# The S5 scan chain of a bidirectional hybrid backbone: VectorE's scan and its products in a PSUM bank instead of SBUF

## The chip, the cores and the metric

The kernel runs on one Trainium2 chip, as one program on all 8 of its cores. Each core has the engines TensorE (PE), VectorE (DVE), ScalarE (ACT), GpSimd (POOL) and SyncE (SP, which only issues DMAs here), a memory SBUF of 128 partitions that all of these reach, and eight banks of PSUM, which PE writes and VectorE and ScalarE read and write. The metric is the time of one execution on the device, in microseconds (us), of the slowest core.

## What is computed

Two layer passes of a diffusion backbone (a context of 256 tokens, and 1024 latent tokens that start from the context's final states). Each layer has a Gated-DeltaNet branch, an S5 branch, gates that merge the two, and a SwiGLU mixer. The part that matters here is the S5 branch: 64 groups of 16 channels with 64 complex states each, scanned over the tokens in both directions.

```python
def s5_direction(u, h0_re, h0_im, a_re, a_im, log_dt, b_re, b_im, c_re, c_im, reverse):
    lam = lax.complex(a_re, a_im)
    a_bar = jnp.exp(lam * dt)
    b_bar = ((a_bar - 1.0) / lam)[..., None] * lax.complex(b_re, b_im)
    bu = complex(einsum('blgp,gnp->blgn', u, real(b_bar)), einsum('blgp,gnp->blgn', u, imag(b_bar)))
    bu = bu.at[:, pos].add(a_bar * lax.complex(h0_re, h0_im))
    _, hs = lax.associative_scan(_scan_combine, (a_seq, bu), reverse=reverse, axis=1)
    y = einsum('blgn,gpn->blgp', real(hs), c_re) - einsum('blgn,gpn->blgp', imag(hs), c_im)
    return y, real(hs[:, pos]), imag(hs[:, pos])
...
y_s = gelu(y_f + y_r + d * u)
```

## The kernel before

Each core owns a window of 192 tokens and all channels. Its program is a row of phases, one after another: norms and modulation, the DeltaNet heads, then `phase_s5`, then `phase_tail` (gates, output projection, mixer). Each phase is written as one instruction stream per engine, in an order fixed by hand; the engines meet through semaphores. The change lies in `phase_s5` alone.

`phase_s5` first multiplies 16 gate tiles on PE (`gates`), and then goes through 16 blocks of 4 groups (`NB` = 16, `GB` = 4; `DG` = 8 rows are 4 groups in 2 directions). The window's 192 tokens are 24 chunks of 8 (`NCW` = 24), so the scan runs over chunks: 25 positions (`POS5`) for each of 8 rows, 200 numbers in each partition. The partitions are the 64 states, once for the real and once for the imaginary part. The complex recurrence is made real by a rotation: chunk inputs are multiplied by cosine and sine tables, the scan then has a real decay, and its result is rotated back.

What the engines do in block b, with the lines of the profile:

- **VectorE** (loop in `_(dve)`): products of the context part of the chunk inputs (`ctx_products`, L2105, four, from PSUM), a copy (L2106) and a sum (L2108); the rotated inputs `g_in` and `g_tmp` out of PSUM (L2114, L2116, two each; L2115 are small copies); the states of block b-1 (`states`, L2066, two additions of `pq` and `p_swapped` into `h_block`); the input weights of block b+2 (`input_tables`, L1718 two products and L2058); the slot states (L2123, L2126); `g_swapped` is added to `g_in` (L2128); a reduction to `edge` (L2130); `join` (L2079, which completes the rows of the convolution kernel); `take_outputs` of block b-2 (L2073, out of PSUM); the first position of `g_in` (L2135); the scan (L2139, `scan_decay` and `g_in` into `g_scan`); and its products with cosine and sine (L2142, two, into the halves of `pq`).
- **POOL**: `scaled_weights` of a block ahead (L1824 to L1830, six), the imaginary half of that block's input weights (`input_weights`, L1718, two into `wt_im`), then `output_weights` of the block behind it (L1847, four, and L1849), which waits until PE has made the outputs of an earlier block (`s_yt`).
- **PE**: `chunk_inputs(b+1)` (L1898, the product that VectorE's next block reads), `turn_outputs(b-2)` (L1923), `kernel_rows(b+1)` (L1885), `turn_weights(b+2)` (L1872, eight transposes of the input weights into `turned`, two PSUM banks), `outputs(b-1)` (L1913, L1917), and then some products of the modulation (L300), which wait for `s_ytc`, ScalarE's copy of the outputs.
- **ScalarE**: swaps of the two halves of the partitions (`swap`, L1981 and L1982: of the slot sums, of `g_tmp`, of `edge`, of `pq`'s second half), `own_inputs` (L2004, L2005), the copy of `turned` into `w` (`weights`, L1970), the copy of the kernel rows (L1977), `signs` (L1996, L1997), the copy of the outputs (`output_rows`, L1989) and the decay of the next scan (L2028).
- **SP**: after `join` it stores the kernel rows (L1752), waits for that, loads them back in another shape (L1759), stores the outputs of an earlier block (L1747), and then loads the weights and the tables (`s_records`) of the block four ahead (L1738, L1730 to L1732).

The lines of VectorE's block around the scan:

```python
into = gd[:, :, 1:]
...
dve.tensor_tensor(into, into, gsw[:, :, :], ALU.add)
...
dve.tensor_tensor(gd[:, :, 0], edge[:, :, 0], edge_swapped[:, :], ALU.add)
...
dve.tensor_tensor_scan(line(gs), line(decay), line(gd), 0.0, ALU.mult, ALU.add)
dve.drain().then_inc(s_scan, 1)
for i in range(2):
    o = dve.tensor_tensor(split(pq[:, i, :, :]), split(gs[:, :, 0:NCW]), field(("cos", "sin")[i], b)[:, :, :, 0:NCW], ALU.mult)
```

All of `g_in`, `g_scan`, `pq` and `h_block` lie in SBUF. PSUM's banks 0 to 3 hold the chunk inputs, bank 4 the kernel rows, banks 5 and 6 the turned weights, bank 7 the outputs.

## Time and profile before

| | us |
|---|---|
| median of the runs | 1415.33 (2 runs, 1413.36 to 1417.3) |
| the profiled execution's own time | 1416.83 |
| its span on the slowest core, core 2 | 1415.2 |
| spans of the other cores | 1392.8 to 1412.5 |

The profile is of one execution, on its slowest core. A busy time counts an instruction from its start to its end, also when it stands still in between because another engine holds what it needs. "Idle before" is the time for which the engine had nothing running ahead of an instruction, with what ended that time. The times of a timeline are microseconds from the span's start. The granted clock is the share of full speed that TensorE was allowed.

### The profile page before, as it was taken

Reading aid. Unit: us, or ns where it says so; the run is one execution under the profiler, and the core shown is the slowest. Engines: PE = TensorE matmul, PEld = TensorE weight load, DVE = VectorE, ACT = ScalarE, POOL = GpSimd, SP = SyncE. Lnnn points to the kernel's source line nnn. Section 1 sums busy time; section 2 is a strip of 40 time slices with the busy share of each in tenths; the row PEclk is TensorE's granted clock in tenths of the full one; section 3 lists DMA queues with packets and bytes.
Section 4 is the critical chain, followed back from the end, with each engine's and each line's share of the span. In section 5 each row is a group of like instructions: output and inputs, shape, how many; then the busy total and the mean of one; then the engine's idle time right before and its main releaser. Section 6 shows DMA issues by size and latency. Waiting matters only on the chain. (4 is left out here: it accounts for less than half of the span.)

```text
span 1415.2 us, 31112 instructions; the slowest of 8 cores (1392.8 to 1415.2 us)
## 1 busy us (share of the span) xinstructions
PE 1059.1 (75%) x10822; PEld 861.9 (61%) x10826; DVE 903.9 (64%) x1996; ACT 583.7 (41%) x1274; POOL 477.4 (34%) x547
## 2 busy tenths in 40 slices
PE   3603988778788788878989948755666567689997
PEld 1202676557556665657666648645656557579996
DVE  5874767565774657565523324789899946556765
ACT  3242354433723364434633123413332326466654
POOL 1593234033131414142233224398788710000000
PEclk9655999799997899789999978756667759889999
DMA  8714130002010120003133328645544427847874
GB/s 237 235 34 148 42 98 16 18 16 75 17 32 16 31 60 17 17 17 88 35 70 68 68 67 239 189 99 132 154 131 138 117 48 212 285 153 237 268 254 145
DMA packets 91113, 152.85 MB, mean 108 GB/s; under 512 B 24400, under 2 KB 60640, under 8 KB 90832
## 3 DMA queue, kind: packets, MB, share of 16 engines
q1 hardware_dynamic: 73408, 144.20, 34.7%
q10 hardware_dynamic: 16896, 5.24, 1.7%
q0 software_dynamic: 656, 1.42, 0.8%
q8 instruction: 90, 1.47, 0.4%
q14 instruction: 63, 0.52, 0.1%
HBM read 136.91 MB, written 13.93 MB: 107 GB/s over the span
## 5 line engine op out<-in xcount | busy, mean ns | idle before, releaser
L284 PE MATMUL bank<-hn,w_pair 128*128 128x396 bf16 (+5 forms) x2112 | 368.1, 325 | 13.4 <-DVE k_ch L1471 6.4
L284 PEld LDWEIGHTS bank<-hn,w_pair 128*128 128x128 bf16 x2112 | 207.8, 103 | 120.8 <-issue 34.5
L260 ACT ACTIVATE w_pair<-w_raw 128x1024 bf16<-128x1024 f32 x156 | 162.9, 1046 | 141.1 <-PE tail_bank L284 33.5
L269 DVE TENSOR_TENSOR w_pair<-w_raw,w_pair 128x1024 bf16<-128x1024 f32 (+1 forms) x113 | 143.8, 1273 | 114.0 <-ACT w_pair L260 111.1
L269 POOL TENSOR_TENSOR w_pair<-w_raw,w_pair 128x1024 bf16<-128x1024 f32 x43 | 91.6, 2130 | 321.5 <-ACT w_pair L260 320.8
L300 PE MATMUL s_banks<-cond_silu,ada_raw 128*128 128x1 f32 x384 | 65.4, 302 | 46.7 <-ACT y_rows L1989 39.7
L300 PEld LDWEIGHTS s_banks<-cond_silu,ada_raw 128*128 128x128 f32 x384 | 64.5, 264 | 50.9 <-issue 50.9
L284 PE MATMUL tail_bank<-hn,w_pair 128*128 128x192 bf16 x1056 | 91.5, 250 | 4.2 <-DVE hn L2366 3.8
L284 PEld LDWEIGHTS tail_bank<-hn,w_pair 128*128 128x128 bf16 x1056 | 88.7, 99 | 7.0 <-issue 6.5
L1471 DVE SCALAR_TENSOR_TENSOR k_ch<-bank,conv_w_t,k_ch 128x128 f32<-128x128 f32 (+1 forms) x256 | 76.3, 352 | 18.8 <-ACT k_ch L1302 12.8
L1898 PE MATMUL s_banks<-u_block,w 128*128 128x137 f32 x256 | 61.9, 433 | 32.8 <-ACT w L1970 30.1
L1406 ACT ACTIVATE u<-bank 128x128 f32<-128x128 f32 x88 | 22.0, 278 | 153.3 <-PE bank L1239 152.2
L1471 DVE SCALAR_TENSOR_TENSOR v_ch<-bank,conv_w_t,v_ch 128x128 f32<-128x128 f32 (+1 forms) x256 | 76.9, 353 | 13.1 <-ACT v_ch L1302 6.0
L1898 PEld LDWEIGHTS s_banks<-u_block,w 128*128 128x128 f32 x256 | 57.9, 327 | 33.7 <-issue 33.6
L284 PE MATMUL s_banks<-hn,w_pair 128*128 128x192 bf16 x384 | 38.3, 267 | 18.4 <-PEq L219 12.1
L1591 DVE SCALAR_TENSOR_TENSOR state_chain<-state_chain,carry,bank 128x128 f32<-128x128 f32 x72 | 22.0, 343 | 44.2 <-PE bank L1257 44.0
L1223 PE MATMUL bank<-state_chain,k_ch 128*128 128x128 f32 x112 | 21.2, 318 | 36.8 <-DVEq L1568 36.8
L284 PEld LDWEIGHTS s_banks<-hn,w_pair 128*128 128x128 bf16 x384 | 36.3, 106 | 19.9 <-issue 19.2
L1847 POOL TENSOR_TENSOR cc<-c_signed,s_records 128x576 f32<-128x576 f32 x32 | 40.7, 1293 | 16.5 <-PE s_banks L1917 16.5
L284 PE MATMUL tail_bank<-acts,w_pair 128*128 128x192 bf16 x528 | 44.7, 246 | 2.0 <-DVE w_pair L269 1.8
L284 PEld LDWEIGHTS tail_bank<-acts,w_pair 128*128 128x128 bf16 x528 | 43.3, 98 | 3.2 <-issue 3.0
L1223 PEld LDWEIGHTS bank<-state_chain,k_ch 128*128 128x128 f32 x112 | 16.7, 211 | 44.7 <-issue 44.5
(391 smaller groups left out, 2257.9 us busy)
## 6 DMA issues: line engine op xcount, KB each, us to landing
w_raw<-in_w_gu SPq DMA_DIRECT2D x44, 512.0 KB, 4.8
w_raw<-in_w_qkvz SPq DMA_DIRECT2D x32, 512.0 KB, 4.0
ada_raw<-in_w_ada SPq DMA_DIRECT2D x24, 512.0 KB, 5.1
ada_raw<-in_w_ada_rows SPq DMA_DIRECT2D x16, 512.0 KB, 6.1
w_raw<-in_w_down SPq DMA_DIRECT2D x16, 512.0 KB, 4.7
u_block<-scratch_u SPq DMA_DIRECT2D x16, 320.0 KB, 4.9
x_t<-in_x SPq DMA_DIRECT2D x8, 560.0 KB, 20.2
scratch_u<-k_ch ACTq DMA_DIRECT2D x16, 272.0 KB, 3.6
```

The costliest lines, as they stand in the source:

```text
L260: act.activation(K.w_pair[:, q % PAIRS, 0, 0:kt, :], K.w_raw[:, q % RAW, 0:kt, :], ACT.Copy).then_inc(K.w_high, 1)
L269: eng.tensor_tensor(K.w_pair[:, q % PAIRS, 1, 0:kt, :], K.w_raw[:, q % RAW, 0:kt, :], K.w_pair[:, q % PAIRS, 0, 0:kt, :], ALU.subtract).th ...
L284: mm = pe.matmul(out, K.w_pair[:, q % PAIRS, w, k, :], x(a, k), start=begin and i == 0, stop=end and i == n - 1)
L300: mm = pe.matmul(out, raw[:, n % raw.shape[1], k, :], K.cond[:, k, 0:1], start=k == 0, stop=k == KT - 1)
L1223: pe.matmul(bank[:, c, 0:C], unit(k_ch[:, par, a], un, k_rev[:, a]), state_of(c, j), start=True, stop=True).then_inc(s.ks, 1)
L1406: act.activation(u[:, c, :], bank[:, c, C:2 * C], ACT.Copy).then_inc(s.u, 1)
L1471: o = dve.scalar_tensor_tensor(out=dst, in0=src, scalar=col, in1=dst, op0=ALU.mult, op1=ALU.add)
L1591: o = dve.scalar_tensor_tensor(out=sv, in0=sv, scalar=K.carry[:, un, PAIR * g + a:PAIR * g + a + 1], in1=bank[:, c, 2 * C:3 * C], op0=ALU. ...
L1847: pool.tensor_tensor(dst[:, rows, :, :], csign[:, b % 2, i, rows, :].unsqueeze(2).to_broadcast(sh), powers.unsqueeze(3).to_broadcast(sh), ...
L1898: mm = pe.matmul(x[:, d, g, :], w1[:, b % 2, n, :], u[:, b % U_RING, g, X_FROM[d]:X_FROM[d] + X5], start=True, stop=True)
```

## The change

`g_in` moves from SBUF into PSUM bank 6, the scan writes over its own input there, and the product with the cosine (`p_re`) goes to the same bank; the product with the sine (`p_im`) stays in SBUF. `g_scan` and `pq` are gone. To free bank 6, the turned weights get one bank instead of two: `turn_weights` and `weights` do their work in two halves of four matrices, and each half of the transposes waits until ScalarE has copied the half before it. The second half of the transposes stands behind `outputs(b-1)` on PE; the first half's copy stands at the end of ScalarE's block b, the second half's where the whole copy stood.

```diff
-        gd, gs = f("g_in", [P, DG, POS5]), f("g_scan", [P, DG, POS5])
-        pq, psw = f("pq", [P, 2, DG, NCW]), f("p_swapped", [P, DG, NCW])
+        p_im, psw = f("p_im", [P, DG, NCW]), f("p_swapped", [P, DG, NCW])
-        turned = bank[:, 5:7, :].rearrange("p b (g c) -> p (b g) c", c=P)
+        turned = bank[:, 5, :].rearrange("p (g c) -> p g c", c=P)
+        gd = bank[:, 6, 0:DG * POS5].rearrange("p (n c) -> p n c", c=POS5)
+        p_re = bank[:, 6, 256:256 + DG * NCW].rearrange("p (n c) -> p n c", c=NCW)
...
-                def turn_weights(b):
+                def turn_weights(b, half):
                     pe.wait_ge(s_wre, b + 1)
-                    if b:
-                        pe.wait_ge(s_w, b)
-                    for n in range(DG):
-                        mm = pe.transpose(turned[:, n, :], flat(wt[0][:, n, :, :]), K.ident[:, :])
+                    if b or half:
+                        pe.wait_ge(s_w, 2 * b + half)
+                    for n in range(GB):
+                        mm = pe.transpose(turned[:, n, :], flat(wt[0][:, half * GB + n, :, :]), K.ident[:, :])
                     mm.then_inc(s_turned, 1)
...
                     if b + 2 < NB:
-                        turn_weights(b + 2)
+                        turn_weights(b + 2, 0)
                     if b:
                         outputs(b - 1)
+                    if b + 2 < NB:
+                        turn_weights(b + 2, 1)
...
-                def weights(b):
-                    act.wait_ge(s_turned, b + 1)
+                def weights(b, half):
+                    act.wait_ge(s_turned, 2 * b + half + 1)
                     if b >= 2:
                         act.wait_ge(s_x, b - 1)
-                    act.activation(w1[:, b % 2, :, :], turned, ACT.Copy).then_inc(s_w, 1)
+                    act.activation(w1[:, b % 2, half * GB:half * GB + GB, :], turned, ACT.Copy).then_inc(s_w, 1)
...
                         own_inputs(b + 1)
-                        weights(b + 1)
+                        weights(b + 1, 1)
...
-                    swap(psw[:, :, :], pq[:, 1, :, :], 1.0).then_inc(s_psw, 1)
+                    swap(psw[:, :, :], p_im[:, :, :], 1.0).then_inc(s_psw, 1)
+                    if b + 2 < NB:
+                        weights(b + 2, 0)
                     if b:
                         output_rows(b - 1)
...
-                        last = dve.tensor_tensor(h[:, rows, :], pq[:, 0, rows, :][:, :, order], psw[:, rows, :][:, :, order], ALU.add)
+                        last = dve.tensor_tensor(h[:, rows, :], p_re[:, rows, :][:, :, order], psw[:, rows, :][:, :, order], ALU.add)
...
-                    dve.tensor_tensor_scan(line(gs), line(decay), line(gd), 0.0, ALU.mult, ALU.add)
+                    dve.tensor_tensor_scan(line(gd), line(decay), line(gd), 0.0, ALU.mult, ALU.add)
                     dve.drain().then_inc(s_scan, 1)
                     for i in range(2):
-                        o = dve.tensor_tensor(split(pq[:, i, :, :]), split(gs[:, :, 0:NCW]), field(("cos", "sin")[i], b)[:, :, :, 0:NCW], ALU.mult)
+                        o = dve.tensor_tensor(split((p_re, p_im)[i][:, :, :]), split(gd[:, :, 0:NCW]), field(("cos", "sin")[i], b)[:, :, :, 0:NCW], ALU.mult)
```

Ahead of the loop, between the gate tiles, both blocks' turns are split in the same way: `turn_weights(0, 0)`, `turn_weights(0, 1)` after the first five gates and `turn_weights(1, 0)`, `turn_weights(1, 1)` after the tenth. On ScalarE `weights(0, 0)` and `weights(0, 1)` stand where `weights(0)` stood, and `weights(1, 0)` is new, after the first `own_inputs`.

TensorE's order in block 1, before. The rows are the chunk inputs (`u_block,w`), the kernel rows (`cc,b_scaled`), the turned weights (`ident,wt_re`), the outputs (`m_block` and `h_block`) and the modulation (`cond_silu`).

```order
L1898 MATMUL s_banks<-u_block,w 128x137 x8
L1885 MATMUL s_banks<-cc,b_scaled 32x128 x8
L1872 MATMUL s_banks<-ident,wt_re 128x128 x8
L1913 MATMUL s_banks<-m_block,u_block 32x128 x4
L1917 MATMUL s_banks<-cc,h_block 32x128 x8
```

And with the change:

```order
L1899 MATMUL s_banks<-u_block,w 128x137 x8
L1886 MATMUL s_banks<-cc,b_scaled 32x128 x8
L1873 MATMUL s_banks<-ident,wt_re 128x128 x4
L1914 MATMUL s_banks<-m_block,u_block 32x128 x4
L1918 MATMUL s_banks<-cc,h_block 32x128 x8
L1873 MATMUL s_banks<-ident,wt_re 128x128 x4
L300 MATMUL s_banks<-cond_silu,ada_raw 128x1 x8
```

Four of the eight transposes now stand behind the outputs and ahead of the modulation.

ScalarE's order from the end of one block to the middle of the next, before; `w<-s_banks` is the copy of the turned weights.

```order
L1981 ACTIVATE p_swapped<-pq 64x192
L1982 ACTIVATE p_swapped<-pq 64x192
L2028 ACTIVATE scan_decay<-s_records 128x8x24
L1981 ACTIVATE slot_swapped<-slot_sums 64x56
L1982 ACTIVATE slot_swapped<-slot_sums 64x56
L2004 ACTIVATE u_block<-u_block,s_d_tp 128x4
L2005 ACTIVATE u_block<-u_block,s_d_tp 128x4
L1970 ACTIVATE w<-s_banks 128x1024
```

And with the change:

```order
L1987 ACTIVATE p_swapped<-p_im 64x192
L1988 ACTIVATE p_swapped<-p_im 64x192
L1976 ACTIVATE w<-s_banks 128x512
L2036 ACTIVATE scan_decay<-s_records 128x8x24
L1987 ACTIVATE slot_swapped<-slot_sums 64x56
L1988 ACTIVATE slot_swapped<-slot_sums 64x56
L2010 ACTIVATE u_block<-u_block,s_d_tp 128x4
L2011 ACTIVATE u_block<-u_block,s_d_tp 128x4
L1976 ACTIVATE w<-s_banks 128x512
```

One copy of 1024 columns has become two of 512, the first of them at the end of the block before.

## Rows read from the trace of the kernel before

**Rows 1.** The page's 40 slices of the span: VectorE.

```profile
DVE  5874767565774657565523324789899946556765
```

**Rows 2.** The windows view: us, busy time (and count) of each engine, clock, DMA.

```profile
966.00:1122.00 156.00, 100.64 (x840) 89.92 (x840) 144.48 (x281) 51.42 (x160) 127.57 (x125) 0.71 0.50 135
```

**Rows 3.** VectorE's `join` (L2079) of blocks 3 and 13 in the timeline.

```profile
965.75 0.48 DVE L2079 SCALAR_TENSOR_TENSOR k_rows<-strip_eye,s_skip,k_rows 128x16 f32<-128x16 f32 x1
...
1121.90 0.23 DVE L2079 SCALAR_TENSOR_TENSOR k_rows<-strip_eye,s_skip,k_rows 128x16 f32<-128x16 f32 x1
```

**Rows 4.** Groups by line, 965.7 to 1121.9: busy us, mean ns | idle before.

```profile
L2142 DVE TENSOR_TENSOR pq<-g_scan,s_records 128x192 f32<-128x192 f32 x20 | 15.5, 817 | 1.2
...
L2066 DVE TENSOR_TENSOR h_block<-pq,p_swapped 128x96 f32<-128x96 f32 x20 | 12.4, 660 | 0.0
L2139 DVE TENSOR_TENSOR_SCAN g_scan<-scan_decay,g_in 128x200 f32<-128x200 f32 x10 | 11.3, 1135 | 1.4
...
L1847 POOL TENSOR_TENSOR cc<-c_signed,s_records 128x576 f32<-128x576 f32 x20 | 24.7, 1253 | 7.9 <-PE s_banks L1917 7.9
...
L1824 POOL TENSOR_TENSOR b_scaled<-bc_block,s_records 128x128 f32<-128x128 f32 x9 | 7.0, 782 | 11.2 <-DMA s_records<-scratch_t 10.9 <-issue 0.3
```

**Rows 5.** Single lines of the program, whole span: ns min/median/max, first and last start.

```profile
L2139 DVE TENSOR_TENSOR_SCAN g_scan<-scan_decay,g_in x16: 573/1266/1282, 911.4 to 1148.3; 128x200 f32<-128x200 f32 x16
...
L2142 DVE TENSOR_TENSOR pq<-g_scan,s_records x32: 348/358/1319, 912.1 to 1149.4; 128x192 f32<-128x192 f32 x32
...
L2066 DVE TENSOR_TENSOR h_block<-pq,p_swapped x32: 244/249/2287, 917.9 to 1150.9; 128x96 f32<-128x96 f32 x32
...
L2116 DVE TENSOR_TENSOR g_tmp<-s_banks,s_records x32: 244/247/250, 906.1 to 1144.1; 128x96 f32<-128x96 f32 x32
L2105 DVE TENSOR_TENSOR ctx_products<-s_banks,s_records x64: 606/611/625, 901.5 to 1140.8; 128x448 f32<-128x448 f32 x64
```

**Rows 6.** The timeline of blocks 6 to 8: start, us, engine, line.

```profile
1014.12 0.48 DVE L2079 SCALAR_TENSOR_TENSOR k_rows<-strip_eye,s_skip,k_rows 128x16 f32<-128x16 f32 x1
...
1016.85 2.67 POOL L1847 TENSOR_TENSOR cc<-c_signed,s_records 128x576 f32<-128x576 f32 x2
1017.44 2.29 DVE L2142 TENSOR_TENSOR pq<-g_scan,s_records 128x192 f32<-128x192 f32 x2
...
1026.01 0.62 POOL L1824 TENSOR_TENSOR b_scaled<-bc_block,s_records 128x128 f32<-128x128 f32 x1 [1.35 <-DMA s_records<-scratch_t]
...
1030.01 2.08 POOL L1718 TENSOR_TENSOR wt_im<-b_scaled,s_records 128x512 f32<-128x512 f32 x2 [0.24 <-issue]
...
1033.71 2.29 POOL L1847 TENSOR_TENSOR cc<-c_signed,s_records 128x576 f32<-128x576 f32 x2 [1.62 <-PE s_banks L1917]
...
1038.39 2.61 POOL L1849 TENSOR_TENSOR cc<-cc,cc_im 128x1152 f32<-128x1152 f32 x1
...
1038.83 2.45 DVE L2066 TENSOR_TENSOR h_block<-pq,p_swapped 128x96 f32<-128x96 f32 x2
...
1041.21 1.71 DVE L1718 TENSOR_TENSOR wt_re<-b_scaled,s_records 128x512 f32<-128x512 f32 x2
...
1046.11 0.84 DVE L2079 SCALAR_TENSOR_TENSOR k_rows<-strip_eye,s_skip,k_rows 128x16 f32<-128x16 f32 x1
```

**Rows 7.** The same timeline: ScalarE's copy of the turned weights, PE's transposes, `take_outputs`.

```profile
1025.06 1.00 ACT L1970 ACTIVATE w<-s_banks 128x1024 f32<-128x1024 f32 x1
...
1030.70 0.26 DVE L2073 COPY y_block<-s_banks 128x96 f32<-128x96 f32 x1 [0.90 <-PE s_banks L1923]
...
1031.46 1.21 PE L1872 MATMUL s_banks<-ident,wt_re 128*128 128x128 f32 x8
```

**Rows 8.** PE's timeline in block 4: the longer modulation and what follows it.

```profile
988.29 6.96 PE L300 MATMUL s_banks<-cond_silu,ada_raw 128*128 128x1 f32 x32 [5.13 <-ACT y_rows L1989]
```

**Rows 9.** Among the gate tiles: ScalarE's `own_inputs`, PE's next gates, a late weight tile.

```profile
876.95 6.12 PE L284 MATMUL s_banks<-hn,w_pair 128*128 128x192 bf16 x72
...
877.09 0.29 ACT L2005 ACTIVATE u_block<-u_block,s_d_tp 128x4 f32<-128x4 f32 x1
...
896.28 1.06 ACT L260 ACTIVATE w_pair<-w_raw 128x1024 bf16<-128x1024 f32 x1 [1.40 <-DMA w_raw<-in_w_br_a]
```

More of the change, by code:

```diff
@@ L1892, in chunk_inputs @@
                     pe.wait_ge(s_first, b + 1)
-                    pe.wait_ge(s_w, b + 1)
+                    pe.wait_ge(s_w, 2 * b + 2)
                     if b:
@@ L1932, in _ @@
                 modulation(0, 1)
-                turn_weights(0)
+                turn_weights(0, 0)
+                turn_weights(0, 1)
                 gates(5, 8)
@@ L1937, in _ @@
                 kernel_rows(0)
-                turn_weights(1)
+                turn_weights(1, 0)
+                turn_weights(1, 1)
                 gates(10, 13)
@@ L1952, in _ @@
                     if b + 2 < NB:
-                        turn_weights(b + 2)
+                        turn_weights(b + 2, 0)
                     if b:
                         outputs(b - 1)
+                    if b + 2 < NB:
+                        turn_weights(b + 2, 1)
+                    if b:
                         if b + 1 < NB:
@@ L2016, in _ @@
                 gates(3, 5)
-                weights(0)
+                weights(0, 0)
+                weights(0, 1)
                 gates(5, 10)
@@ L2020, in _ @@
                 own_inputs(0)
+                weights(1, 0)
                 gates(10, GATES)
@@ L2053, in input_tables @@
                     if b:
-                        dve.wait_ge(s_turned, b)
+                        dve.wait_ge(s_turned, 2 * b)
                     input_weights(dve, b, 0)
```

## The prediction

> **What bounds the kernel now.** I read the page first, then the windows of the S5 phase, the groups by line, the spread of single lines, and last the timeline of VectorE and POOL beside each other. The page's slices show VectorE nearly full in the stretch of the S5 loop (the 899946 in the right half) [rows 1]. In ten whole blocks of that loop VectorE is busy for 144.5 of 156 us, POOL for 127.6, PE for 100.6 [rows 2]. From `join` of block 3 to that of block 13 it is 1121.90 - 965.75 = 156.15 us, so one block takes 15.6 us [rows 3], and VectorE is its bound on the face of it.
>
> But much of this busy time is standing still. The two additions of `states` take 244 ns at best and 660 ns in the mean of the ten blocks, the products `pq` 348 and 817, the scan 573 and 1135 [rows 4, 5]. These three read two tensors from SBUF. VectorE's instructions of the same loop with one input in PSUM never stretch: L2116 stays between 244 and 250 ns in 32 instances, L2105 between 606 and 625 in 64 [rows 5]. Where they stretch, the timeline shows POOL inside an instruction: the first addition starts at 1038.83, and the two end at 1041.28, just behind POOL's long L1849, which runs from 1038.39 to 1041.00 [rows 6]. I read that as a turn-taking: a VectorE instruction with two SBUF inputs waits until POOL's current one is over, and POOL's next waits for it in return (the first two L1847 take 2.67 us beside the `pq` pair, and 2.29 without it [rows 6]).
>
> What stretches on the three edited lines is, in ten blocks, 10 x 0.562 (scan) + 20 x 0.469 (`pq`) + 20 x 0.416 (additions) = 5.6 + 9.4 + 8.3 = 23.3 us, 2.3 a block [rows 4, 5]. This is the most that the edit can take out. The question is how much of it comes back at the next instruction that needs both SBUF inputs.
>
> **The loop that sets a block's length.** One round goes over two blocks. From the end of `join` of block 6 (1014.60) it takes 11.4 us until SP has stored and reloaded the kernel rows and brought the tables that POOL waits for (1026.01); POOL's six scaled weights take 4.0 (to 1030.01) and `wt_im` 2.1 (to 1032.09); it waits 1.6 for PE's outputs (to 1033.71); the five instructions of `output_weights` take 7.3 (to 1041.00). VectorE, which was held by the last of them, goes on with the rest of the addition and the weights of L1718, and ends the `join` of block 8 at 1046.95, 5.95 later. The sum is 32.35 us [rows 6]. The ten blocks have 31.2 for two.
>
> **The change part by part.**
>
> *The scan, its products and L2128 lose their stall.* VectorE comes out of the `pq` pair up to 2.3 us earlier (0.7 of the scan, and 2.29 less twice 0.35 of the pair [rows 5, 6]), and runs freely through L2105, the sum and L2114 to L2116. But then come the additions, now free, and right behind them L1718, both of whose inputs stay in SBUF. If POOL is in L1849 there, L1718 waits for the same end of it. So the gain is kept only as far as L1849 itself ends earlier. I take three pieces for each two blocks. First, the L1847 are no longer stretched by the `pq` pair: 2.67 - 2.29 = 0.4. Second, L1718 starts with the end of L1849 and no longer behind two additions: 0.35 (two of 244 ns, which overlap).
>
> *The halves.* Third, ScalarE's copy ahead of `chunk_inputs` shrinks from 1.00 to about half, so PE starts 0.5 earlier, and `take_outputs`, which waited 0.90 for PE's L1923, comes 0.5 earlier; and only half of the 1.21 us of transposes stands before the outputs, 0.6 more [rows 7]. The outputs come 1.1 us earlier, and POOL's wait for them, 7.9 us in ten blocks [rows 4], shrinks by up to that much a round, as from 1.6 to 0.5 in the round above. The copy of 512 columns at the end of ScalarE's block and PE's second half-turn lie in PE's idle time ahead of the modulation, which is 5.13 us in block 4 [rows 8]; if that cover went they would cost some 0.5 + 0.6 = 1.1 a block. They do so once in these ten blocks, where the modulation has 32 matmuls, 6.96 us, with `chunk_inputs` straight behind it [rows 8]: I charge 1.1 and give that round no gain from PE.
>
> In five rounds: 4 x (0.4 + 0.35 + 1.1) + (0.4 + 0.35 - 1.1) = 7.05 us.
>
> *The other six blocks.* Blocks 0 and 1 wait for their first loads, and POOL, which works ahead, runs out of blocks before the last ones. I give block 2 and blocks 13 to 15 together 2 us, at about the rate of the ten.
>
> *The gate tiles.* PE's second half-turns now wait there for ScalarE. The one for block 1 waits until `own_inputs` has ended (877.38) and the new copy (0.5) is made, and turns for 0.5: 878.4, where PE now goes on with gates at 876.95 [rows 9]. That is 1.4 us; the one for block 0 adds about 0.6. Most of it is caught later, as ScalarE waits 1.40 us for the weight tile of the last gate [rows 9]. I charge 0.7 of 2.0.
>
> *VectorE writing to PSUM.* The trace has no row of it. Reading costs nothing: 96 columns take 247 ns from PSUM and 249 from SBUF in the median [rows 5]. From above, a chain that reads and writes one bank at half the rate would add a second element time: (611 - 247) / (448 - 96) = 1.03 ns a column [rows 5], over 200 columns of scan, 192 of L2128, 192 of L2114 and 192 of the cosine product 0.8 us a block, 13 us in 16. From below, 96 columns at that rate leave 0.15 us of fixed time, and seven instructions could not save more than 1 us a block. Either end lies mostly in the time in which VectorE would stand before L1718 anyway, over 2 us now; only L2128's 0.2 a block lies in the loop. I take 0, since the nearest rows show no difference, and keep -3 to +3.
>
> Here the Trainium skill speaks against the change: VectorE: DVE Perf Modes, section "The TRN2 errata", gives a VectorE instruction a fixed part of 120 cycles from PSUM against 58 from SBUF, at 0.96 GHz. By that, six instructions a block that newly read PSUM would cost 6 x 65 ns = 0.39 us, 6 us in 16 blocks as an estimate from that page, and leave the time near 1413. The two medians above do not show it for 96 columns, and I go by them.
>
> The sum: 7.05 + 2 - 0.7 = 8.35, say 8.4 us. Against the profiled execution's own 1416.8 that is 1408.4; the median of the runs stands 1.5 lower, so the forecast is 1407 us, 0.6% less. What comes behind S5 is another phase, which starts when this one is over and moves with it.
>
> **The rivals.**
>
> *All of it moves on, or the lock stays* (L1718 waits out everything that the scan gave, or one SBUF input beside a PSUM one is enough to be held). For it: L1718 stands right behind the additions. Against it: POOL waited 10.9 us for tables and 7.9 for PE in the ten blocks [rows 4], so it is not full; and L2116 is not held. Time: 1414 to 1416.
>
> *Nothing moves on.* VectorE gets so far ahead that it does L1718 before POOL starts L1849, and the round is cut. POOL's own work is 12.8 us a block [rows 2], so a block could fall by the whole 2.3 us to 13.3: 2.3 x 13 blocks = 30 us, 1385. Against it: VectorE would have to be ahead by all of L1849, 2.6 us, and the L1847 before it hold it as well. It is partly met where phases drift.
>
> *Slower: PE's new wait.* After the outputs PE waits for ScalarE's first half copy, which waits for the sine product and its swap; behind that wait stand the second half-turn, the modulation and `chunk_inputs` of the next block but one, and for these waits VectorE. It decides where the modulation ends later than VectorE's L2116: then each block pays the 1.1 us. With 16 matmuls the modulation is about half of the 6.96 us, and there is room; if I have that wrong by a us or two, 13 blocks pay up to 14 us, and without any gain the time is 1429, slower by 1%. More would take PSUM's upper bound on top.
>
> **How the numbers follow.** Forecast (1400 to 1412) 0.62; all moves on 0.18; nothing moves on, in part or wholly, 0.10; slower 0.10. What a measurement of this kernel can tell from no change is about 2%, 28 us. Only the whole of the second rival gives more than that: 0.05. Of the slower case about 0.02 lies beyond 2% (1444). The rest, 0.93, lies within. The range takes in the first rival, the half of the second that is a partial cut, and the nearer part of the slower one: 1392 to 1419.
>
> **What would show it.** Right: the scan at 573 ns, its products near 350 and the additions near 247 in every block; L1718 stretched in most blocks, to the end of L1849; a block of about 14.9 us; POOL's wait for PE's outputs about halved. Wrong: stretched scans still (the lock stays); L1718 unstretched and blocks near 13.3 (nothing moves on); PE straight from the modulation into `chunk_inputs` in most blocks, with VectorE waiting long before `take_outputs` (the slower rival); a scan clearly above 573 ns with POOL idle (PSUM's price).

## The result and the profile after

The changed kernel takes 1404.5 us in the median (11 runs, 1399.5 to 1407.7) where the kernel before takes 1415.2 (8 runs beside them): a ratio of 0.992, 95% interval 0.9905 to 0.9935, or 11.3 us less. Executions in which the cores of a die took longer at a lower granted clock are left out of all times and ratios (here two of the kernel before, 1467 and 1474 us). The profiled execution of the changed kernel took 1402.8 us; its slowest core is core 7, with a span of 1401.3 us. All rows of "after" are from that core; those of before are from core 2, so I compare patterns and sums and not single instants. In the changed code VectorE's additions are L2076, the input weights L1719 and L2068, `join` L2089, `take_outputs` L2083, the scan L2149 and its products L2152; POOL's scaled weights are L1825 to L1831, its output weights L1848 and L1850.

The stalls on the three edited lines are gone, in every instance. Single lines of after, whole span, ns min/median/max (compare [rows 5]):

```profile
L2149 DVE TENSOR_TENSOR_SCAN s_banks<-scan_decay,s_banks x16: 578/579/579, 913.0 to 1131.8; 128x200 f32<-128x200 f32 x16
...
L2152 DVE TENSOR_TENSOR s_banks<-s_banks,s_records x16: 366/367/367, 913.7 to 1132.5; 128x192 f32<-128x192 f32 x16
...
L2076 DVE TENSOR_TENSOR h_block<-s_banks,p_swapped x32: 250/251/258, 920.0 to 1134.4; 128x96 f32<-128x96 f32 x32
```

The scan's maximum falls from 1282 to 579 ns, the additions' from 2287 to 258. Next, the windows over the ten blocks (us, then busy time and count of PE, weight loads, VectorE, ScalarE, POOL; compare [rows 2]) and the `join` of blocks 3 and 13 in VectorE's timeline ([rows 3]):

```profile
966.00:1109.00 143.00, 103.14 (x839) 92.55 (x840) 135.46 (x279) 51.88 (x168) 117.01 (x125) 0.69 0.54 147
```

```profile
965.36 0.35 DVE L2089 SCALAR_TENSOR_TENSOR k_rows<-strip_eye,s_skip,k_rows 128x16 f32<-128x16 f32 x1
...
1108.87 0.23 DVE L2089 SCALAR_TENSOR_TENSOR k_rows<-strip_eye,s_skip,k_rows 128x16 f32<-128x16 f32 x1
```

Ten blocks now take 143.5 us where they took 156.15: 14.35 a block. That is the slowest core of each profile; in the mean of the eight cores a block went from 15.63 to 14.41 us. VectorE's busy time falls by 9.0 us only. The groups by line tell why; after, ten blocks (busy us, mean ns | idle before), first VectorE's and POOL's, then PE's two waits for the halves:

```profile
L1719 DVE TENSOR_TENSOR wt_re<-b_scaled,s_records 128x512 f32<-128x512 f32 x20 | 30.8, 1578 | 0.0
...
L1848 POOL TENSOR_TENSOR cc<-c_signed,s_records 128x576 f32<-128x576 f32 x20 | 22.9, 1165 | 0.0
...
L2116 DVE COPY slot_states<-h 128x8 f32<-128x8 f32 x10 | 8.9, 888 | 0.0
L1825 POOL TENSOR_TENSOR b_scaled<-bc_block,s_records 128x128 f32<-128x128 f32 x9 | 7.1, 794 | 17.2 <-DMA s_records<-scratch_t 17.2
...
L2149 DVE TENSOR_TENSOR_SCAN s_banks<-scan_decay,s_banks 128x200 f32<-128x200 f32 x10 | 5.8, 579 | 1.4
...
L2076 DVE TENSOR_TENSOR h_block<-s_banks,p_swapped 128x96 f32<-128x96 f32 x20 | 4.2, 252 | 0.0
...
L2152 DVE TENSOR_TENSOR s_banks<-s_banks,s_records 128x192 f32<-128x192 f32 x10 | 3.7, 367 | 1.2
...
L2152 DVE TENSOR_TENSOR p_im<-s_banks,s_records 128x192 f32<-128x192 f32 x10 | 3.5, 348 | 0.0
```

```profile
L1899 PE MATMUL s_banks<-u_block,w 128*128 128x137 f32 x160 | 39.6, 441 | 15.6 <-ACT w L1976 15.6
...
L1873 PE MATMUL s_banks<-ident,wt_re 128*128 128x128 f32 x77 | 15.1, 326 | 20.4 <-ACT w L1976 20.4
```

Before, two of these lines, which the earlier rows did not hold, read so in its ten blocks:

```profile
L1718 DVE TENSOR_TENSOR wt_re<-b_scaled,s_records 128x512 f32<-128x512 f32 x20 | 15.9, 833 | 0.0
...
L2106 DVE COPY slot_states<-h 128x8 f32<-128x8 f32 x10 | 2.6, 258 | 0.0
```

So the edited lines gave up 5.5 (scan, 11.3 to 5.8), 8.3 (products, 15.5 to 7.2) and 8.2 us (additions, 12.4 to 4.2): 22.0 of the 23.3 of the prediction. L1719 took 14.9 of it back (15.9 to 30.8) and a copy of 8 columns 6.3 (2.6 to 8.9), together 21.2. The stall went to the next VectorE instructions that the change had not touched. A fourth line gave up 4.7 us (6.7 to 2.0 in ten blocks) although both of its inputs lie in SBUF before and after: the sum for the first position of `g_in`. Single lines, whole span, before and after:

```profile
L2135 DVE TENSOR_TENSOR g_in<-edge,edge_swapped x16: 164/294/1082, 911.0 to 1148.0; 128x8 f32<-128x8 f32 x16
```

```profile
L2145 DVE TENSOR_TENSOR s_banks<-edge,edge_swapped x16: 161/176/372, 912.7 to 1131.4; 128x8 f32<-128x8 f32 x16
```

In the changed kernel it falls between two of POOL's instructions (in one block from 994.83 to 995.01, with POOL idle from 994.85 to 995.09). And yet the block is 1.26 us shorter, so what sets it is not the sum of VectorE's stalls; I read it as the round over two blocks. POOL no longer waits for PE's outputs ahead of L1848 (7.9 us before, none now), and VectorE waits before `take_outputs` once, for 0.4 us, where its waits of before came to 5.5. In PE's rows the two waits for ScalarE's half copies are large, 36 us in ten blocks (before, PE waited there 20.8 at the chunk inputs and 32.0 ahead of the modulation), but since VectorE waits for PE only those 0.4 us and POOL not at all, they lie beside the path.

One round in after's timeline (start, us, engine, line), from the `join` of block 5 to that of block 7; compare [rows 6]:

```profile
994.12 0.35 DVE L2089 SCALAR_TENSOR_TENSOR k_rows<-strip_eye,s_skip,k_rows 128x16 f32<-128x16 f32 x1
...
1006.20 0.95 POOL L1825 TENSOR_TENSOR b_scaled<-bc_block,s_records 128x128 f32<-128x128 f32 x1 [1.76 <-DMA s_records<-scratch_t]
...
1009.47 2.08 POOL L1719 TENSOR_TENSOR wt_im<-b_scaled,s_records 128x512 f32<-128x512 f32 x2 [0.24 <-issue]
1011.51 2.29 POOL L1848 TENSOR_TENSOR cc<-c_signed,s_records 128x576 f32<-128x576 f32 x2
...
1012.89 0.94 DVE L2116 COPY slot_states<-h 128x8 f32<-128x8 f32 x1
...
1016.19 2.62 POOL L1850 TENSOR_TENSOR cc<-cc,cc_im 128x1152 f32<-128x1152 f32 x1
...
1016.63 0.41 DVE L2076 TENSOR_TENSOR h_block<-s_banks,p_swapped 128x96 f32<-128x96 f32 x2
1016.96 3.00 DVE L1719 TENSOR_TENSOR wt_re<-b_scaled,s_records 128x512 f32<-128x512 f32 x2
...
1022.87 0.35 DVE L2089 SCALAR_TENSOR_TENSOR k_rows<-strip_eye,s_skip,k_rows 128x16 f32<-128x16 f32 x1
```

Read it as the prediction read the round of before: 994.47 is the end of `join`. (The row of 1006.20 says "DMA": those are the tables.) L2116 starts at 1012.89 and ends at 1013.83, with POOL's first two L1848, which end at 1013.80. The additions pass beside L1850 unhindered, and L1719 behind them is held until L1850 ends at 1018.81.

| piece of the round | before, us | after, us | predicted change | measured |
|---|---|---|---|---|
| `join` end to tables | 11.41 | 11.73 | 0 | +0.32 |
| six scaled weights | 4.00 | 3.27 | 0 | -0.73 |
| `wt_im` | 2.08 | 2.04 | 0 | -0.04 |
| POOL's wait for PE's outputs | 1.62 | 0 | -1.1 | -1.62 |
| output weights | 7.29 | 7.30 | -0.4 | 0 |
| L1850's end to `join`'s end | 5.95 | 4.41 | -0.35 | -1.54 |
| sum | 32.35 | 28.75 | -1.85 | -3.6 |

Two blocks in the mean of ten are 31.23 before and 28.70 after.

### The profile page after: what moved, and what is told of

Read it like the earlier page. It is cut to its first block and busy times, and to the rows that moved or that the text cites. A ratio compares the mean times of both kernels' runs of the same rounds, so it can differ in the third digit from the quotient of the medians.

```text
span 1401.3 us, 31194 instructions; the slowest of 8 cores (1385.4 to 1401.3 us)
## 1 busy us (share of the span) xinstructions
PE 1065.4 (76%) x10826; PEld 863.2 (62%) x10826; DVE 891.2 (64%) x1996; ACT 585.8 (42%) x1290; POOL 466.2 (33%) x547
## 3 DMA queue, kind: packets, MB, share of 16 engines
q1 hardware_dynamic: 73408, 144.20, 34.8%
## 5 line engine op out<-in xcount | busy, mean ns | idle before, releaser
L1873 PE MATMUL s_banks<-ident,wt_re 128*128 128x128 f32 x128 | 25.9, 336 | 27.5 <-ACT w L1976 27.5
L1719 DVE TENSOR_TENSOR wt_re<-b_scaled,s_records 128x512 f32<-128x512 f32 x32 | 42.8, 1379 | 3.6 <-POOLq L1832 3.6
```

The lines of the kernel that those rows point to most:

```text
L1719: o = eng.tensor_tensor(wt[i][:, rows, :, :], bs[:, b % BS_RING, i, rows, :].unsqueeze(2).to_broadcast(sh), field(("pa_re", "pa_im")[i], b ...
L1873: mm = pe.transpose(turned[:, n, :], flat(wt[0][:, half * GB + n, :, :]), K.ident[:, :])
```

## The experiments

The theory after the result: the stall moves on to L1719, and what counts is the round over POOL. Its rivals: the halves bring part of the gain; VectorE is the bound; the tables are. Each kernel was run beside the kernel before on its chip. "Block" is a tenth of the time from `join` 3 to `join` 13 on the profiled core.

**The halves alone.** The scan chain back in SBUF; the turned weights still in two halves of one bank.

```diff
+        gd, gs = f("g_in", [P, DG, POS5]), f("g_scan", [P, DG, POS5])
+        pq, psw = f("pq", [P, 2, DG, NCW]), f("p_swapped", [P, DG, NCW])
+        p_re, p_im = pq[:, 0, :, :], pq[:, 1, :, :]
...
-                    dve.tensor_tensor_scan(line(gd), line(decay), line(gd), 0.0, ALU.mult, ALU.add)
+                    dve.tensor_tensor_scan(line(gs), line(decay), line(gd), 0.0, ALU.mult, ALU.add)
```

> Half of the change alone: the weights are turned in two halves of one bank, but g_in, g_scan and both products lie in SBUF as before. Theory A (the gain comes from the scan chain in PSUM, and the halves bring PE's outputs and so POOL's output weights a little earlier): 1411 to 1416 us, blocks near 15.3 us, scan, products and additions stretched as before, and POOL's wait for PE's outputs below the 7.9 us in ten blocks of before. Rival B (the halves carry most of the gain): 1404 to 1409. Rival C (the halves cost, PE's wait for the half copy shows in front of the chunk inputs): 1418 or more.

Measured: ratio 1.0015 (0.9993 to 1.0037), block 15.79. The time, 1418.4 us, lies in the third theory's range, but the kernel before took 1416.2 beside it, so no cost is shown. The group of POOL's first output weights, ten blocks:

```profile
L1848 POOL TENSOR_TENSOR cc<-c_signed,s_records 128x576 f32<-128x576 f32 x20 | 24.9, 1266 | 7.4 <-PE s_banks L1918 7.4
```

POOL waits 7.4 us for PE, about as before (7.9). The halves bring no measurable gain; the 1.1 us a round that I gave them is refuted.

**The cosine product back in SBUF.** The scan stays in PSUM, so only the additions read two SBUF tensors again.

```diff
+        p_re, p_im, psw = f("p_re", [P, DG, NCW]), f("p_im", [P, DG, NCW]), f("p_swapped", [P, DG, NCW])
...
-        p_re = bank[:, 6, 256:256 + DG * NCW].rearrange("p (n c) -> p n c", c=NCW)
```

> As changed, but the product with the cosine goes to SBUF again, so that the two additions of states read two SBUF tensors. Theory A (what a free addition gains, the next instruction L1719 loses at the same end of POOL's L1850): the additions stretch to some 2.4 us a block, L1719 shrinks by as much, blocks 14.4 to 14.8 us, time 1404 to 1410. Rival B (a stall costs what it measures, and 11 us of additions come back): 1413 to 1417.

Measured: ratio 0.9931 (0.9915 to 0.9947), block 14.66. Groups of a stretch of some ten blocks (the first and third with 22 instances):

```profile
L1718 DVE TENSOR_TENSOR wt_re<-b_scaled,s_records 128x512 f32<-128x512 f32 x22 | 23.8, 1120 | 0.0
L1847 POOL TENSOR_TENSOR cc<-c_signed,s_records 128x576 f32<-128x576 f32 x20 | 22.9, 1167 | 0.0
...
L2075 DVE TENSOR_TENSOR h_block<-p_re,p_swapped 128x96 f32<-128x96 f32 x22 | 14.8, 710 | 0.0
```

The additions take the stall again (710 ns for 252), and the input weights behind them have that much less of it (1120 for 1578): it is one stall, handed from line to line. Most of the gain is there without the cosine product in PSUM, and POOL's wait for PE is gone already (in three blocks it waits for VectorE's sum of the input weights in its place, 8.8 us in all). So that wait hung on the scan and its products, not on the additions.

**The cosine product alone in PSUM.** The reverse: additions free, scan and products in SBUF.

```diff
+        gd, gs = f("g_in", [P, DG, POS5]), f("g_scan", [P, DG, POS5])
...
-                    dve.tensor_tensor_scan(line(gd), line(decay), line(gd), 0.0, ALU.mult, ALU.add)
+                    dve.tensor_tensor_scan(line(gs), line(decay), line(gd), 0.0, ALU.mult, ALU.add)
```

> The other part alone: the scan and its input and output lie in SBUF as before, and only the product with the cosine goes to PSUM, so that only the additions of states are freed. Theory A (a free addition hands its stall to L1719): scan and products stretched as before, blocks 15.2 to 15.7 us, 1411 to 1419. Rival B (a stall that goes is a gain): 11 us less than with the halves alone, 1406 to 1409.

Measured: ratio 0.9988 (0.9952 to 1.0024), block 15.51. Groups of its ten blocks:

```profile
L1848 POOL TENSOR_TENSOR cc<-c_signed,s_records 128x576 f32<-128x576 f32 x20 | 24.8, 1261 | 6.2 <-PE s_banks L1918 6.2
...
L2152 DVE TENSOR_TENSOR p_im<-g_scan,s_records 128x192 f32<-128x192 f32 x10 | 11.2, 1123 | 0.0
L2152 DVE TENSOR_TENSOR s_banks<-g_scan,s_records 128x192 f32<-128x192 f32 x10 | 9.3, 933 | 1.2
...
L2076 DVE TENSOR_TENSOR h_block<-s_banks,p_swapped 128x96 f32<-128x96 f32 x20 | 4.1, 247 | 0.0
```

Freed additions by themselves bring no measurable gain: their 8.3 us of stall are gone, the products took 5.0 of it (11.2 + 9.3 for 15.5), and POOL's wait is still 6.2.

**The copy of L2116 on ScalarE**, to give VectorE back what that copy loses.

```diff
+                    act.activation(split(ysum[:, :, SLOTS:SLOTS + 1]), dg(h0, b).unsqueeze(3), ACT.Copy)
...
-                    dve.tensor_copy(split(ysum[:, :, SLOTS:SLOTS + 1]), dg(h0, b).unsqueeze(3))
```

> As changed, but the small copy into slot_states (L2116, 0.95 us a block beside POOL where it needs 0.17) is made by ScalarE. Theory A (VectorE has time to spare before L1719, which then waits longer for the same L1850): blocks stay at 14.4, time 1402 to 1406, L1719 longer by 0.8 us a block. Rival B (VectorE's own instructions set the block): blocks 13.6, 10 us less, 1393 to 1397.

Measured: ratio 0.9892 (0.9861 to 0.9922), block 14.20 (14.38 in the mean of the cores, for 14.41); the interval overlaps the changed kernel's. The group of the input weights:

```profile
L1719 DVE TENSOR_TENSOR wt_re<-b_scaled,s_records 128x512 f32<-128x512 f32 x20 | 34.8, 1783 | 0.0
```

VectorE came earlier and stood longer in L1719, 34.8 for 30.8 us. VectorE has slack; it is not the bound.

**The tables requested a block earlier.**

```diff
+                load_table(4)
...
-                        load_table(b + 4)
+                    if b + 5 < NB:
+                        load_table(b + 5)
```

> As changed, but SP loads the tables (s_records) one block earlier. Theory A (a block's length is set by the round join, tables, POOL's weights, L1850, L1719, join, over two blocks): POOL's idle 1.8 us a block before L1825 goes, blocks 13.4 to 14.1 us, time 1396 to 1401. Rival B (VectorE's own instructions with their stalls set it): blocks stay at 14.4, 1403 to 1406. Rival C (POOL, never idle, holds the other VectorE instructions longer, and gives it back): also 1403 to 1406, but with POOL's idle time gone and L2068 and L2133 stretched.

Measured: ratio 0.99 (0.9864 to 0.9936), block 14.17 (14.12 in the mean of the cores). Groups of two of POOL's scaled weights:

```profile
L1829 POOL TENSOR_TENSOR b_scaled<-bc_block,s_records 128x128 f32<-128x128 f32 x9 | 11.4, 1269 | 0.0
L1828 POOL TENSOR_TENSOR b_tmp<-bc_block,s_records 128x128 f32<-128x128 f32 x9 | 8.1, 905 | 0.0
```

POOL's 17.2 us of waiting for tables fell to 0, and in its place POOL stood still inside instructions that take 0.4 us when free. L1719 fell from 30.8 to 23.8, and the sum of 8 columns that was L2145 took 7.4 for 2.0. The time cannot be told from the changed kernel's. The block became 0.3 us shorter in the mean of the cores, less than the first theory wanted, and block 0 took 14.3 for 11.6 (the added load stands ahead of SP's first store there). So the wait for the tables does not set the block alone: right beneath it lie the turns that POOL and VectorE take at SBUF. The third theory comes nearest, though the two lines that it named did not stretch.

**POOL's subtraction left out.**

```diff
-                    pool.tensor_tensor(now, now, ctmp[:, :, :, :], ALU.subtract).then_inc(s_cc, 1)
+                    pool.drain().then_inc(s_cc, 1)
```

> As changed, but POOL's last step of the output weights (L1850, the subtraction of the imaginary part, 2.62 us a block) is left out. Theory A (L1719 waits for exactly this instruction, and under it lies the chain through PE's chunk inputs): L1719 at 0.7 us each or held by a short one, the waits before take_outputs come back, blocks 12.3 to 13.0 us, time 1382 to 1392. Rival B (POOL's other instructions hold VectorE in its place): blocks 13.5 to 14.2, 1396 to 1403.

Measured: 1387.6 us, ratio 0.9766 (0.9705 to 0.9827), block 13.55 (13.20 in the mean of the cores). POOL's first scaled weight:

```profile
L1825 POOL TENSOR_TENSOR b_scaled<-bc_block,s_records 128x128 f32<-128x128 f32 x9 | 3.7, 408 | 34.8 <-DMA s_records<-scratch_t 32.3 <-PE s_banks L1886 2.5
```

POOL has 2.65 us of work less in each block; the block lost 0.8 us, 1.2 in the mean of the cores, and POOL's wait for tables doubled. The time is in the first theory's range; the block is longer than it said. POOL's instruction on the round counts, but the way from `join` over SP's store and reload takes over: SP waits 30.0 us in ten blocks for its store of the kernel rows to land, where it waited 15.0 in the changed kernel.

**The kernel before again, and the gate tiles.** The first is the kernel before, for the scatter of its phases; the third is the changed kernel with gate products between PE's half-turns, and ScalarE's work on three gates ahead of its second half copy, as in the diff; the second has that, the earlier tables and the moved copy together.

```diff
                 turn_weights(0, 0)
-                turn_weights(0, 1)
                 gates(5, 8)
+                turn_weights(0, 1)
...
                 turn_weights(1, 0)
-                turn_weights(1, 1)
                 gates(10, 13)
+                turn_weights(1, 1)
...
                 weights(0, 0)
+                gates(5, 8)
                 weights(0, 1)
-                gates(5, 10)
+                gates(8, 10)
```

> The kernel before once more, for a second profile. Asked of it: the time from the first gate product to the first context product (64.2 us in the mean of the cores in the first profile, 65.8 with the change) and from the end of S5 to the end (252.0 against 255.5). Theory A (the split turns among the gates cost about 1.6 us, and the tail's difference is only scatter between executions): 64 and 253 to 256. Rival B (the scatter makes both): 65 to 66 and 253 to 256. Rival C (the tail is really slower with the change): 64 and 251 to 252.

> As changed, with three edits: the second half-turns among the gates stand after three more gate tiles, so that PE does not wait for ScalarE there; the tables come one block earlier, without delaying the start of the loop; and the copy into slot_states is ScalarE's. Theory A (the gates cost the change 1.5 to 2 us, the round over the tables 0.2 to 0.5 us a block): 1396 to 1400, 64 us from the first gate product to the first context product, blocks 13.8 to 14.1. Rival B (each of these is given back elsewhere): 1402 to 1405.

> The changed kernel, but PE turns the first two blocks' weights behind the first five gate products and three more gates are made ahead of the first context products. Theory A (the gates that the change moved cost the path 1.6 to 2.3 us): first gate product to first context product back to 63.4 us from 65.8, and 1.5 to 2.3 us off the changed kernel's time, about 0.9985 of it. Rival: what the gates give back is taken again by a later start of the blocks or by the tail, and the time stays within 0.5 us of the changed kernel's.

The kernel before took 1415.1 us again, in one run, and 1420.3 in the median of thirteen others on the same chip. The measure for the gates is the time from the first gate product to the first of `ctx_products`, mean of the eight cores. Five profiles have whole turns or gates between the half-turns: the two of before and three edited kernels, 63.4 to 64.2 us, 63.8 in the mean. Nine, the changed kernel's two and seven experiments, have the change's order: 64.9 to 67.0, 66.0 in the mean. The change costs 2.3 us there. PE's timeline there, in after and then in the kernel with the gates moved back:

```profile
879.45 0.66 PE L1873 MATMUL s_banks<-ident,wt_re 128*128 128x128 f32 x4
881.44 0.63 PE L1873 MATMUL s_banks<-ident,wt_re 128*128 128x128 f32 x4 [1.33 <-ACT w L1976]
881.90 6.12 PE L284 MATMUL s_banks<-hn,w_pair 128*128 128x192 bf16 x72
```

```profile
888.70 6.12 PE L284 MATMUL s_banks<-hn,w_pair 128*128 128x192 bf16 x72 [0.40 <-DVE w_pair L269]
894.66 0.60 PE L1873 MATMUL s_banks<-ident,wt_re 128*128 128x128 f32 x4
```

In the first, PE waits 1.33 us between the half-turns for ScalarE; in the second, gates stand in that place. In the whole time it does not show: 0.9919 (0.9888 to 0.995) for the gates alone against 0.9916 (0.9888 to 0.9945) for the changed kernel on the same chip, 0.9878 (0.983 to 0.9926) for all three edits on another, where the second kernel's first theory wanted 1396 to 1400 us and 1405.1 were measured (block 14.41, 14.24 in the mean of the cores). What comes behind S5 scatters by as much: from the last `take_outputs` to the end it is 252.0 us in the mean of the cores in one profile of the kernel before and 254.8 in the other, and 259.1 and 260.0 in those of the two edited kernels, whose code there is the same.

**The changed kernel again, and the subtraction on PE.** The kernel without the subtraction suggested one in which PE does its work: PE adds both halves of the output weights into the same PSUM rows, with ScalarE's copy for the second negated. The imaginary half then needs three buffers, and the ring of chunk inputs has four places instead of five (not in the lines shown).

```diff
-                            mm = pe.matmul(rows_ps[...], two_dirs[...], flat(early(b, n)), start=d == 0, stop=d == 1, skip_group_check=True)
+                            for i, t in enumerate((cc, ctmp)):
+                                mm = pe.matmul(rows_ps[...], two_dirs[...], flat(early(b, n, t)), start=d == 0 and i == 0, stop=d == 1 and i == 1, skip_group_check=True)
...
-                    pool.tensor_tensor(now, now, ctmp[:, :, :, :], ALU.subtract).then_inc(s_cc, 1)
+                    pool.drain().then_inc(s_cc, 1)
...
-                    act.activation(csign[:, b % 2, 1, :, :], bc[:, b % 2, 3, :, :], ACT.Copy).then_inc(s_cs, 1)
+                    act.activation(csign[:, b % 2, 1, :, :], bc[:, b % 2, 3, :, :], ACT.Copy, scale=-1.0).then_inc(s_cs, 1)
```

> The changed kernel once more, beside the three kernels of this call on one chip. Every theory expects 0.990 to 0.994 of the time before, and a block of 14.3 to 14.5 us between the joins of blocks 3 and 13.

> The changed kernel, but POOL's subtraction of the two halves of the output weights is gone: PE adds both halves into the same PSUM rows (twice the products of L1886 and L1918; ScalarE's second signed copy is made negative for it), and the ring of chunk inputs has four places instead of five. Theory A (the two-block round through POOL sets the block; without the subtraction a block took about 13.2 to 13.6 us): block 13.2 to 13.8 us, the time 0.977 to 0.984 of before. Rival: the added products, 0.87 and 0.64 us a block by the changed kernel's rows of PE, or the shorter ring, stand on the round in the subtraction's place, and the block stays at 14.0 to 14.4 us, 0.988 to 0.992.

> The subtraction on PE, the gates moved back and the tables requested a block earlier, together. Theory A (POOL waits for tables at the head of the shortened round, 3.5 us a block where the subtraction was left out): earlier tables shorten the round again, block 12.6 to 13.4 us, and the time is 0.970 to 0.978 of before. Rival: POOL's own work, full and stretched, is the bound by then, earlier tables bring nothing, and only the gates' 1.5 to 2.3 us come off the kernel with the subtraction on PE.

Measured: the changed kernel 0.9916, 1404.3 us, block 14.46; with the subtraction on PE 0.9799 (0.9764 to 0.9834), 1387.3 us, block 13.50; with the gates and tables as well 0.9799 (0.9772 to 0.9825), 1388.0 us, block 13.48. In the mean of the cores the blocks are 14.37, 13.19 and 13.31. Groups of ten blocks with the subtraction on PE, and then POOL's wait in the third:

```profile
L1886 PE MATMUL s_banks<-cc_im,b_scaled 128*32 128x128 f32 x160 | 10.4, 325 | 0.0
L1919 PE MATMUL s_banks<-cc_im,h_block 128*32 128x128 f32 x160 | 9.4, 287 | 0.0
...
L1825 POOL TENSOR_TENSOR b_scaled<-bc_block,s_records 128x128 f32<-128x128 f32 x10 | 4.0, 402 | 32.2 <-DMA s_records<-scratch_t 28.9 <-PE s_banks L1886 3.3
```

```profile
L1827 POOL TENSOR_TENSOR b_scaled<-bc_block,s_records 128x128 f32<-128x128 f32 x9 | 5.2, 576 | 28.3 <-DMA bc_block<-in_s_bc 28.3
```

The block is that of the kernel without the subtraction (13.19 and 13.20), so PE's added products cost nothing that shows, and the kernel with the subtraction on PE is faster than both kernels of the case. The earlier tables and the gates bring nothing more, and the first theory for the three edits is refuted, but not for the reason that the rival gave: POOL is not full. It waits for the weights `bc_block` instead, 28.3 us where it waited 28.9 for tables. SP requests these in the same place, behind the store of the kernel rows; for this store to land SP waits 49.3 us in the ten blocks.

## Why the prediction was right or wrong

The time was right: 1407 predicted, 1404.5 measured, 0.6% forecast and 0.8% found, inside the forecast's own range. Several of its steps were not.

*The lock.* Right. The three edited lines stopped stretching altogether, and the stall moved to the next instruction with two SBUF inputs, and to a copy. The experiment with the cosine product in SBUF shows the handing over by itself. Here the Trainium skill agrees: SBUF — State Buffer, section "Who interferes with whom", says that a VectorE instruction with at most one SBUF input, outside its two-port modes, does not contend with GpSimd.

*The round.* The form was right, and the sizes were not. The ten blocks gave 12.6 us where I summed 7.05. Of my three pieces, the first (0.4, POOL's L1847 unstretched) was counted in the wrong place: the pair that was stretched by `pq` stands in the 11.4 us until the tables, whose end it doesn't set; the round's own output weights took 7.29 and 7.30. The second (0.35, L1718 starts with L1849's end) was 1.54: the two products end 1.15 us behind L1850 where they ended 1.92 behind L1849, and the way from there to the end of `join` took 3.26 for 4.03, with a `join` of 0.35 for 0.84 us in it. The six scaled weights gave 0.73 that I had not seen. With the tables early the block fell by only 0.3 us, so the round as I wrote it is one limit, with another close beneath.

*The halves.* This step failed. I credited them with 1.1 us a round by PE's earlier outputs; alone they gave nothing, and POOL's wait for PE stayed at 7.4 us. The wait did vanish, but with the scan and its products: gone with them alone, 6.2 us with the additions alone. This is the path that the prediction put at nothing: it held that what the scan gives back is lost again in front of L1718, and did not follow it to PE. ScalarE waits for VectorE's slot sums (L2108), and its copy of the weights, which PE needs for its chunk inputs, comes behind their swap. Mean of the cores and of ten blocks, us from the end of `join`, and POOL's wait:

| | before | halves alone | cosine alone in PSUM | cosine back in SBUF | changed |
|---|---|---|---|---|---|
| VectorE's slot sums end | 8.86 | 9.30 | 9.26 | 7.35 | 7.24 |
| PE's chunk inputs start | 11.36 | 11.76 | 11.71 | 9.44 | 9.27 |
| PE's outputs end | 18.27 | 18.45 | 18.25 | 16.39 | 16.06 |
| POOL's wait for PE, a block | 0.79 | 0.77 | 0.70 | 0.06 | 0.04 |

So PE's outputs come 2.2 us earlier, and not by the halves. ScalarE's wait and the copy before and, with one half of the copy, after:

```profile
1024.13 0.25 ACT L1981 ACTIVATE slot_swapped<-slot_sums 64x56 f32<-64x56 f32 x1 [3.01 <-DVE slot_sums L2108]
...
1025.06 1.00 ACT L1970 ACTIVATE w<-s_banks 128x1024 f32<-128x1024 f32 x1
```

```profile
1016.01 0.25 ACT L1987 ACTIVATE slot_swapped<-slot_sums 64x56 f32<-64x56 f32 x1 [3.30 <-DVE slot_sums L2118]
...
1016.96 0.57 ACT L1976 ACTIVATE w<-s_banks 128x512 f32<-128x512 f32 x1
```

*The other blocks.* I gave 2 us to block 2 and to 13 to 15. In the mean of the cores and of two profiles of each kernel, block 2 went from 20.2 to 16.2 us (from its first `ctx_products` to that of the next block), and blocks 13 to 15 together became 0.6 longer: 3.4 in sum.

*The gate tiles.* I charged 0.7 of 2.0, since ScalarE's wait of 1.40 us would catch the rest. It did not: 2.3 us.

*VectorE writing to PSUM.* Right: near 0. The scan takes 579 ns for 573, the additions 251 for 249; the cosine product takes 367 where the sine product, from the same source into SBUF, takes 348. By the Trainium skill, VectorE: DVE Perf Modes, section "The TRN2 errata", each instruction that newly reads PSUM should take 65 ns more, an estimate from that page (120 cycles for 58, at 0.96 GHz). The 6 and 2 ns here do not agree with it.

*The sum.* S5 as a whole, from the first `ctx_products` to the last `take_outputs`, took 254.6 us before and 238.9 after in the mean of the cores: 15.7 less, where I had 9.05. With 2.3 lost at the gates, 13.4 should be left; 11.3 were measured, with an interval of 9.2 to 13.4 (0.9905 and 0.9935 of 1415.2). So two errors of opposite effect, an S5 gain set 6.6 too low and a gate loss set 1.6 too low, made the sum look better than its terms, which is luck; the rest is within what the tail scatters.

*The rivals.* That all moves on is refuted, as is that nothing does: L1719 is stretched in every block of the regular stretch. PE's new wait is real, 20.4 us at the half-turns, but the wait at the chunk inputs fell from 20.8 to 15.6, and VectorE hardly ever waits for what follows. The bound of 13.3 us a block that I gave the second rival is reached only when POOL's subtraction goes as well (13.2 in the mean of the cores).

## What to carry to other kernels

Stall time on a line is a poor estimate of what freeing it brings (here 22.0 us freed, 12.6 gained): follow the round that sets the period, and price only its pieces. Where two engines take turns at a memory, removing the waiting on one instruction moves it to the next that needs both; to shorten the period, take work off the other engine's instructions that lie on the round (here one subtraction, given to PE). An edit with two parts needs each part alone before a gain is put to either.

## What the hardware showed that was not expected

- A VectorE copy of 8 columns, SBUF to SBUF, is held by POOL as well: 165 ns at best, 943 in the median of after, in the round above to the end of POOL's running pair. The Trainium skill, SBUF — State Buffer, section "Who interferes with whom", names copies among the instructions that can contend, and this row agrees. A reduction of 1792 columns from SBUF is not held: it stays at 2.02 us in every kernel here.
- The lock holds POOL too. With the tables early, scaled weights of 0.40 us took 0.91 and 1.27 in the mean.
- With the chain in PSUM the blocks became regular: the first product of L1719 takes 2.4 us, for 0.68 when free, in nine of the ten blocks, where before the stall wandered between scan, products and additions from block to block.
